# Latent attention: fp32r mask passes, stepwise maxima, strips for the sample queries, earlier turned outputs

### Which function is being tuned?

```python
def mla_prompt_attend(q_nope, q_rope, ckv, kr, w_uk, w_uv):      # 16 heads, 512 queries, causal
    k_nope = einsum('bsc,chd->bshd', ckv, w_uk);  v = einsum('bsc,chv->bshv', ckv, w_uv)
    s = (einsum('bqhd,bkhd->bhqk', qn, k_nope) + einsum('bqhr,bkr->bhqk', qr, kr)) * MLA_SCALE
    s = where(kpos <= qpos, s, -inf)
    o = einsum('bhqk,bkhv->bqhv', softmax(s), v)

def mla_sample_attend(...):                 # 8 sample rows, 2048 cached rows each, gathered by page
    q_lat = einsum('bthd,chd->bthc', q_nope, w_uk) * MLA_SCALE   # the query in latent form
    # per step of pages: s = q_lat.ckv + q_r.kr ; running maximum, sum and latent output
    o = einsum('bthc,chv->bthv', acc / l, w_uv)
# both: x = x + o.reshape(..., 1024) @ w_o
```

### What does the change do?

1. The mask product uses fp32r copies of the identity and the triangle, which ScalarE makes behind the second group of values.
2. Scores are made for query tiles 3, 0, 2, 1, and three semaphore steps let VectorE take maxima, and ScalarE exponentials, before the head's last block is there. The scaling of the maxima is three instructions in place of one.
3. The samples' latent queries: instead of 32 products with the weights as the stationary side and 8 moving columns, 16 products with 32 query columns stationary (the 24 columns behind the samples are not used), four of them in the four column strips, and 256 moving columns. ScalarE copies the result, TensorE turns it in 8 transposes between the second and third group of keys, and VectorE writes it to its place.
4. The turned outputs go in three steps of 12, 12 and 8 blocks. The first two stand in the last two slots, where no scores are left to make. ScalarE first copies them to SBUF. The normalisation of the sample output moves ahead of the last slot's read.
5. The first group of the output projection runs all its products over the first 260 columns, then over the other 260; each tile is waited for by itself, and the sample columns before the second half only.

```diff
@@ -184,17 +184,17 @@
     plan.step("smp qlat")
     for g in range(4):
         plan.step(("uk", g), 1)
+        if g == 1:
+            plan.step("smp qT")
     for g in range(2):
         plan.step(("uv", g), 2)
     plan.step(("att S", 0))
     for h in range(MH + 1):
-        if h + 1 < MH:
-            plan.step(("att S", h + 1))
+        plan.step(("att S", h + 1) if h + 1 < MH else ("att OT", h + 1 - MH))
         plan.step(("att TO", h))
     plan.step("smp T")
-    plan.step("att OT0")
+    plan.step(("att OT", 2))
     plan.step("smp O")
-    plan.step("att OT1")
     for g in range(4):
...
-    CKF = at("kv_latent", [P, 2, T], REGION + 33280)
+    QF = at("queries", [P, (MH + 2) * T], REGION)
+    Q = QF[:, 0:MH * T].rearrange("p (h t) -> p h t", h=MH)
+    CKF = QF[:, MH * T:].rearrange("p (c t) -> p c t", c=2)
+    QLW = at("sample_q_latent_rows", [P, 1024], REGION + 37440)
...
+    IDR = at("identity_r", [P, P], REGION + 59968, F32R)
+    NGR = at("negative_r", [P, P], REGION + 60480, F32R)
...
+    s_part, masks_done = sem("scores_block_full"), sem("masks_ready")
+    S_ORDER = (3, 0, 2, 1)
+    OT_TILES = [(0, 3), (3, 6), (6, 8)]
...
-        for h in range(MH):
-            for ct in range(2):
-                mm = nc.tensor.matmul(PS[:, b + ct, h * NS:(h + 1) * NS], WUKT[:, h, ct * P:(ct + 1) * P],
-                                      Q[0:NOPE, h, NP_:T], start=True, stop=True)
+        for hg in range(4):
+            for j in range(4):
+                h = 4 * hg + j
+                q = h * T + NP_
+                mm = nc.tensor.matmul(PS[32 * j:32 * j + 32, b + hg // 2, (hg % 2) * KVL:(hg % 2 + 1) * KVL],
+                                      QF[0:NOPE, q:q + 32], WUKT[:, h, :], start=True, stop=True)
         mm.then_inc(full(step), 1)
+
+        def latent_turns():
+            b = bank0("smp qT")
+            transposes("smp qT", [(PS[:, b + n // 4, (n % 4) * P:(n % 4 + 1) * P], QLW[:, n * P:(n + 1) * P]) for n in range(8)],
+                       [lambda: wait_free(pe, "smp qlat")])
...
-            wait_free(pe, "smp qlat")
+            wait_free(pe, "smp qT")
...
             e.gemm(pe, ("uk", g), 2, 2, lambda k: (CKH[:, k, :], CKL[:, k, :]), cols=NP_ // 2,
                    before_k=(lambda k: pe.wait_ge(ck_done, k + 1)) if g == 0 else None)
+            if g == 1:
+                latent_turns()
...
-            b = bank0(step)
-            for it in range(NTT):
+                pe.wait_ge(masks_done, 1)
+            b = bank0(step)
+            for it in S_ORDER:
                 n, (bank, col) = (it + 1) * P, s_place[it]
                 nc.tensor.matmul(PS[:, b + bank, col:col + n], Q[:, h, it * P:n], KTT[:, h, 0:n], start=True, stop=False)
-                mm = nc.tensor.matmul(PS[:, b + bank, col + it * P:col + n], IDENT, NEGM, start=False, stop=True)
-            mm.then_inc(full(step), 1)
+                mm = nc.tensor.matmul(PS[:, b + bank, col + it * P:col + n], IDR[:], NGR[:], start=False, stop=True)
+                if it:
+                    mm.then_inc(s_part if it > 1 else full(step), 1)
+
+        def out_transposes(v):
+            t0, t1 = OT_TILES[v]
+            b = bank0(("att OT", v))
+            transposes(("att OT", v), [(PS[:, b + t - t0, it * P:(it + 1) * P], Q[:, 2 * t, it * P:(it + 1) * P])
+                                       for t in range(t0, t1) for it in range(NTT)],
+                       [lambda: wait_free(pe, ("att TO", 2 * t1))])
...
         for h in range(MH + 1):
             if h + 1 < MH:
                 scores(h + 1)
+            else:
+                out_transposes(h + 1 - MH)
             if h:
                 sample_values(h - 1)
...
-        out_transposes(0)
+        out_transposes(2)
...
-        out_transposes(1)
-        for g in range(4):
-            e.gemm(pe, ("wo", g), 2, KD, e.x_rhs,
-                   before_k=(lambda k: pe.wait_ge(ol_done, 1) if k < 4 else wait_free(pe, "att OT1")) if g == 0 else None)
+        def wo_first():
+            step = ("wo", 0)
+            acquire(pe, step)
+            b0 = bank0(step)
+            for half in range(2):
+                cols = slice(half * TH, (half + 1) * TH)
+                if half:
+                    pe.wait_ge(ol_done, 4)
+                for k in range(KD):
+                    n = plan.first[step] + k // 2
+                    for m in range(2):
+                        if not half and m == 0:
+                            if k % 2 == 0:
+                                pe.wait_ge(e.w_split, n + 1)
+                            pe.wait_ge(ol_done, 1 if k < 3 else 2 if k < 6 else 3)
+                        j = 2 * (k % 2) + m
+                        wh, wl = (w[:, n % R, j * P:(j + 1) * P] for w in (e.WH, e.WL))
+                        for w, x, start, stop in ((wh, XH, k == 0, False), (wh, XL, False, False), (wl, XH, False, k == KD - 1)):
+                            mm = nc.tensor.matmul(PS[:, b0 + 2 * m + half, 0:TH], w, x[:, k, cols], start=start, stop=stop)
+                    if half and k % 2:
+                        mm.then_inc(e.w_used if k < KD - 1 else full(step), 1)
+
+        wo_first()
+        for g in range(1, 4):
+            e.gemm(pe, ("wo", g), 2, KD, e.x_rhs)
...
+        step = "smp qlat"
+        wait_full(act, step)
+        b = bank0(step)
+        nc.scalar.activation(QLW[:], PS[:, b:b + 2, :].rearrange("p a c -> p (a c)"), ACT.Copy).then_inc(free(step), 1)
         for g in range(4):
             a.splits(1)
         for g in range(2):
             step = ("uv", g)
             wait_full(act, step)
             b = bank0(step)
+            if g:
+                nc.scalar.activation(IDR[:], IDENT, ACT.Copy)
+                nc.scalar.activation(NGR[:], NEGM, ACT.Copy).then_inc(masks_done, 1)
             nc.scalar.activation(V[:, :, g * 512:(g + 1) * 512], PS[:, b:b + 4, :], ACT.Copy).then_inc(free(step), 1)
 
         def exps(h):
             step = ("att S", h)
-            act.wait_ge(mx_done, h + 1)
             if h >= 2:
                 wait_full(act, ("att TO", h - 2))
                 wait_free(act, ("att TO", h - 2))
             b = bank0(step)
-            for it in range(NTT):
+            for n, it in enumerate((3, 2, 0, 1)):
+                act.wait_ge(mx_done, 3 * h + (1, 2, 2, 3)[n])
                 n0, (bank, col) = block_of(it, 0) * P, s_place[it]
...
+        def turned_high(v):
+            t0, t1 = OT_TILES[v]
+            step = ("att OT", v)
+            wait_full(act, step)
+            b = bank0(step)
+            src = PS[:, b:b + t1 - t0, :]
+            if v < 2:
+                kept = Q[:, 2 * t0 + 1:2 * t1:2, 0:NP_]
+                nc.scalar.activation(kept, src, ACT.Copy).then_inc(free(step), 1)
+                wait_free(act, step)
+                src = kept
+            nc.scalar.activation(XH[:, t0:t1, 0:NP_], src, ACT.Copy).then_inc(oh_done, 1)
+
         exps(0)
         for h in range(MH + 1):
             if h + 1 < MH:
                 exps(h + 1)
+            else:
+                turned_high(h + 1 - MH)
             if h < NCK:
                 sample_exps(h)
             if 2 <= h < 2 + R:
                 a.splits(1)
-        for v in range(2):
-            step = f"att OT{v}"
-            wait_full(act, step)
-            b = bank0(step)
-            nc.scalar.activation(XH[:, 4 * v:4 * v + 4, 0:NP_], PS[:, b:b + 4, :], ACT.Copy).then_inc(oh_done, 1)
-            if v == 0:
-                wait_free(act, "smp O")
-                nc.scalar.activation(XH[:, :, NP_:T], OTS[:], ACT.Copy).then_inc(oh_done, 1)
+        turned_high(2)
+        wait_free(act, "smp O")
+        nc.scalar.activation(XH[:, :, NP_:T], OTS[:], ACT.Copy).then_inc(oh_done, 1)
...
-        step = "smp qlat"
-        wait_full(dve, step)
-        b = bank0(step)
-        for ct in range(2):
-            ins = nc.vector.tensor_copy(QLT[:, ct, :, 0:MH], PS[:, b + ct, 0:MH * NS].rearrange("p (h b) -> p b h", b=NS))
-        ins.then_inc(free(step), 1)
...
+        wait_full(dve, "smp qlat")
...
+            if g == 1:
+                step = "smp qT"
+                wait_full(dve, step)
+                b = bank0(step)
+                turned = PS[:, b:b + 2, :].rearrange("p a (g c j i) -> p c (a g) j i", g=2, c=2, j=4)
+                for ct in range(2):
+                    ins = nc.vector.tensor_copy(QLT[:, ct, :, 0:MH].rearrange("p b (g j) -> p g j b", g=4),
+                                                turned[:, ct, :, :, 0:NS])
+                ins.then_inc(free(step), 1)
...
         def maxima(h):
             step = ("att S", h)
-            wait_full(dve, step)
+            b = bank0(step)
             if h >= 2:
                 wait_free(dve, ("att S", h - 2))
-            b = bank0(step)
-            for it in range(NTT):
+            for it in S_ORDER:
                 bank, col = s_place[it]
+                if it == 1:
+                    wait_full(dve, step)
+                else:
```

(51 more changed lines are left out.)

### What did one profiled run look like?

How to read it: one execution, slowest core, us unless ns; L and a number is a source line. 1 busy time by engine, 2 the same in 40 slices (tenths; PEclk the granted TensorE clock), 3 DMA queues, 4 the chain that set the end, 5 groups by cost and what they waited for, 6 DMA issues and landing times.

```text
span 2420.7 us, 49208 instructions
## 1 busy us (share of the span) xinstructions
PE 2322.9 (96%) x19766; PEld 2258.1 (93%) x19766; DVE 1170.8 (48%) x1796; ACT 762.2 (31%) x1319; POOL 195.7 (8%) x232
## 2 busy tenths in 40 slices
PE   8999999889998899999999999999999989999997
PEld 8999999888787899999999999999988789999996
DVE  5444335765444535444345444335746635444434
ACT  4332323432223423332333233233223323322332
POOL 1000001132100000000000000001114400000000
PEclk9999999999998999999999999999999989999998
DMA  4233233222323222233332323334337712333332
GB/s 138 87 92 99 88 104 101 72 89 80 119 79 131 75 83 88 87 95 95 98 101 86 100 87 91 100 101 131 109 118 244 255 48 86 91 92 94 96 101 92
DMA packets 119473, 249.45 MB, mean 103 GB/s; under 512 B 15216, under 2 KB 15360, under 8 KB 118000
## 3 DMA queue, kind: packets, MB, share of 16 engines
q1 hardware_dynamic: 105408, 193.05, 26.7%
q0 software_dynamic: 13792, 54.43, 6.6%
q10 hardware_dynamic: 144, 0.09, 0.0%
HBM read 237.30 MB, written 9.95 MB: 102 GB/s over the span
## 4 chain that ended last, share of the span: by engine, by line
PE 69%; DVE 4%; issue 2%; ACT 1%; POOL 0%; POOLq 0%; DVEq 0%; ACTq 0%
PE psum L353 59%; PE psum L2095 1%; PE psum L2129 1%; DVE w_low L331 1%; PE psum L2121 1%; PE psum L1034 1%; PE psum L2065 1%; PE psum L2096 1%; PE psum L2039 1%; PE psum L2083 0%; PE psum L2004 0%; PE psum L370 0%; PE psum L1021 0%; DVE keys L2362 0%; PE psum L958 0%
## 5 line engine op out<-in xcount | busy, mean ns | idle before, releaser
L331 DVE TENSOR_TENSOR w_low<-w_raw,w_high 128x512 fp32r<-128x512 f32 x720 | 526.4, 751 | 655.1 <-ACT w_high L325 654.9
L353 PE MATMUL psum<-x_high,w_high 128*128 128x260 f32 x3872 | 786.6, 285 | 45.6 <-DVE w_low L331 18.9
L353 PE MATMUL psum<-x_low,w_high 128*128 128x260 f32 x3872 | 782.7, 284 | 0.0
L353 PE MATMUL psum<-x_high,w_low 128*128 128x260 f32 x3872 | 780.2, 283 | 0.0
L353 PEld LDWEIGHTS psum<-x_high,w_high 128*128 128x128 f32 x3872 | 599.0, 190 | 51.6 <-issue 17.0
L353 PEld LDWEIGHTS psum<-x_low,w_high 128*128 128x128 f32 x3872 | 603.0, 190 | 0.0
L353 PEld LDWEIGHTS psum<-x_high,w_low 128*128 128x128 f32 x3872 | 601.0, 190 | 0.0
L325 ACT ACTIVATE w_high<-w_raw 128x512 fp32r<-128x512 f32 x720 | 434.9, 623 | 515.1 <-PE psum L353 497.8
L353 PE MATMUL psum<-hidden_high,w_low 128*128 128x260 f32 x1408 | 284.0, 283 | 0.0
L353 PE MATMUL psum<-hidden_high,w_high 128*128 128x260 f32 x1408 | 283.2, 282 | 0.0
L353 PE MATMUL psum<-hidden_low,w_high 128*128 128x260 f32 x1408 | 282.9, 282 | 0.0
(11 more groups left out here) (344 smaller groups left out, 1760.8 us busy)
## 6 DMA issues: line engine op xcount, KB each, us to landing
w_raw<-in_weights_dram SPq DMA_DIRECT2D x720, 256.0 KB, 2.7
cache_pages<-in_cache_pages_dram POOLq DMA_DIRECT2D x128, 272.0 KB, 4.2
ret_sample_state<-in_state_ret_dram POOLq DMA_DIRECT2D x2, 2048.0 KB, 8.1
out_ret_s_dram<-ret_sample_state POOLq DMA_DIRECT2D x2, 2048.0 KB, 7.6
residual<-in_x_dram SPq DMA_DIRECT2D x4, 520.0 KB, 6.6
out_y_dram<-residual SPq DMA_DIRECT2D x8, 260.0 KB, 2.2
ssm_sample_state<-in_state_ssm_dram POOLq DMA_DIRECT2D x2, 1024.0 KB, 6.8
out_ssm_s_dram<-ssm_sample_state POOLq DMA_DIRECT2D x2, 1024.0 KB, 5.0
```

Of the source, the lines that this page charges most:

```text
L331: nc.vector.tensor_tensor(WL[:, slot, :], WRAW[:, slot, :], WH[:, slot, :].bitcast(F32), ALU.subtract).then_inc(w_split, 1)
L353: mm = nc.tensor.matmul(PS[:, b0 + 2 * m + half, 0:cols], w, x[:, half * cols:(half + 1) * cols], start=start, stop=stop)
```

### How fast was the old version?

| | before |
|---|---|
| median of 3 executions | 2424.82 us (2419.87 to 2424.89) |
| profiled execution | 2422.35 us, its span 2420.7 us |
| TensorE busy over the span | 2322.9 us (96%) |
| VectorE, ScalarE busy | 1170.8 us (48%), 762.2 us (31%) |
| mean granted TensorE clock | 0.981 of full speed |

### Faster or slower?

Change in run time: -1.1%.

The changed kernel takes 2397.75 us (2393.31 to 2398.48) beside 2424.71 us before: ratio 0.9891, with a 95% interval from 0.9877 to 0.9906. That is 27 us less, and the interval leaves 23 to 30.

A forecast was written before the change was run, and what follows sets the result against it. The prediction took TensorE to bound the kernel, for different reasons in three stretches. It summed 8 - 0.6 + 7 + 1 + 8.5 to about 24 us gained, forecasting 2401 us, range 2395 to 2410, with chance 0.93 of faster.

The forecast's parts named there:

- The mask as one fp32r pass: Attention slots: one pass in place of two leaves half the mask time, 0.45 us per head, 7 us over fifteen slots.
- VectorE leaves 0.6 us of room per slot: Attention slots: VectorE frees the sample values at 1851.45, they start at 1852.14, so up to 0.6 us can be used.
- Changing between fp32 and fp32r passes might stall TensorE: Masks: 0.24 us per change, eight per head, costs 31 us against 17 us gained, giving 2439 us; chance of slower 0.04.
- a narrow fp32r pass might be no cheaper: Masks: a 128-column pass costs no less than two fp32 passes, giving 2408 us; no chance of its own given.
- Maxima in steps: Attention slots: they only shorten ScalarE's wait, perhaps 1 us in the first slot.
- Strips for the latent queries: Ahead of the slots: about 1.8 us of products and 1 us of transposes in place of 10.56 us; 8 us gained.
- the key stage moved up by 9 us or more: Keys behind the latent queries: they start 9 us or more earlier, but VectorE paces them, so 8 us is counted.
- Making the fp32r masks: Behind the last value group: making these copies gives back about 0.6 us.
- The tail: Last slots to output projection: transposes go into waits, normalisation overlaps better, the projection starts about 8.5 us earlier.
- The projection's own passes stay the same: Output projection: its passes were to take the same time as before, no gain or loss.
- The projection needs only the first tiles to start: Output projection: it starts with the first output tiles and no sample output, part of the tail's 8.5 us.

### Why was the prediction right, and which of its terms were off?

The forecast was 2401 us (24 us less), in a range from 2395 to 2410 us, from gains of 8 us ahead of the slots, 7 us of mask passes, 1 us in the first slot and 8.5 us in the tail, less 0.6 us for the copies of the masks. Measured were 2397.75 us. The mechanisms held in the main; three terms were mis-sized, and in the slots and the tail nothing was put down for the clock. In the two traces the four terms came to 27.6 us in place of 24, and stretches that were to stay the same gave 3.6 us back. That the traces then differ by just 24.0 us is luck.

Parts were undone one at a time, in runs beside the kernel before, which took 2421.79 us there (2423.96 us beside the last two, on the projection's halves and on the transposes behind the keys). What a part is worth is given as the difference of two ratios to the kernel before, in us of 2422, and is uncertain by some 5 us.

The main cause of the measured outcome is that the serial work between the last attention slot and the output projection was taken into waits that TensorE had anyway: 24 of 32 transposes, and ScalarE's passes over what they turn. From the last sample values to the projection's first product it took 18.60 us before and takes 7.50 us after. With the first two sets of turned outputs put back behind the slots alone, 16.61 us were measured there, and the kernel took 2406.98 us, 10.7 us of the gain by the ratios. Next come the mask passes (6.8 us, net of their copies) and the strips for the latent queries (4.6 us by the timed runs, which don't tell it from nothing, and 6.2 us by the traces).

- **The mask as one fp32r pass: half the time per mask, 7 us over the slots.** Right. The scores of a head went from 3.14 to 2.65 us, 0.12 us per mask, and the slot from 8.68 to 8.19 us. With the mask alone back in fp32 the slot took 8.69 us and the kernel 2402.03 us. The argument that VectorE leaves 0.6 us of room per slot held too: 0.49 of it is used, and TensorE's passes still follow each other.
- **Changing between fp32 and fp32r passes might stall TensorE, up to a kernel of 2439 us; or a narrow fp32r pass might be no cheaper, 2408 us.** Neither showed. A head has eight such changes now and became shorter.
- **Maxima in steps: perhaps 1 us, in the first slot only.** Right in place. TensorE's wait there is 0.47 us in place of 2.11 us. With the maxima in one step again it was 2.10 us, and the kernel took 2396.10 us, which is not told apart from the changed one. The regular slots don't need the steps: they took 8.19 us without them too, though ScalarE waited long for the maxima (80.1 us in 14 waits before). Slots and first slot together gained 11.1 us in the traces where 8 us were forecast: 7.8 us are the 16 heads' masks, 1.6 us this wait, and 1.6 us a slot near the end that ran in part at half clock in the trace before, which is not shown to be the change's.
- **Strips for the latent queries: 8 us.** The first product was sized right, 1.93 us where 1.8 us was forecast, and the key stage moved up by 9 us or more: VectorE's first copies of keys start 4.99 us behind the first latent product, 15.09 us before. The term was too large: from the first latent product to the first value product 6.2 us were gained. The part that was left out is that the turned queries take a PSUM set between two groups of keys. TensorE waits 2.33 us for that, the third group of keys is copied 7.32 us behind the second where 3.43 us is the usual step, and the clock may fall behind the wait. Where it stayed up, in two other traces with the same strips, the stretch took 17.26 us, a gain of 7.5 us. Moving these transposes behind the keys only moved the wait (18.10 us for the stretch beside 18.58 us), and in that trace slowed the values behind it (14.92 us beside 12.08 us to the first scores). The Trainium skill, "TensorEngine Tiling (Array Packing)", section PSUM Bottleneck, warns that after a tiled product the copy out of PSUM may become what limits. The trace agrees in part: copies out of PSUM decide when the values start, but they are the four passes per group of keys (2.79 us), and ScalarE's copy of the tiled product's own result (1.03 us) holds up nothing.
- **Making the fp32r masks: 0.6 us given back.** It was 0.87 us (12.08 in place of 11.21 us from the first value product to the first scores).
- **The tail: 8.5 us.** Too small, 11.1 us were gained there. The forecast named transposes moved into waits, a better overlap of the normalisation and an earlier start of the projection, and no term for the clock. Before, the 20 value products of the last slot took 4.02 us and the 16 transposes of a set 3.62 us, at granted clocks of 0.56 and 0.50, where 0.50 is 1.2 GHz; after, 2.44 us and 1.47 us for 12. With the turned outputs back behind the slots alone they took 4.21 us, and 4.36 us for 24.
- **The projection's own passes stay the same.** This step failed in this trace: 1.5 us of the tail's gain was lost again in the projection's first group, which ran its first products at a granted clock of 0.50 (13.31 in place of 11.77 us to its first read). In four other traces with the turned outputs in the last slots it took 11.8 us.
- **The projection needs only the first tiles to start.** True and worth little: with its first group run as the others, it started 0.92 us later and the kernel took 2397.33 us, no difference that the runs can tell. What brings its start forward is the place of the transposes and of ScalarE's copies, not the halves.

What stays open is how the last microseconds divide. The parts undone one by one add up to 23.3 us (10.7 for the turned outputs, 6.8 for the masks, 4.6 for the strips and 1.2 for the steps, with nothing for the halves) beside 26.4 us for the whole, well within their uncertainty. The normalisation of the sample output, which also moved, was not tried alone; in the trace before TensorE waited 1.46 us for it, and no longer does. From the second last to the last sample values it takes 8.05 us after and took 9.67 us before, but with the turned outputs put back it was 8.05 us as well, with TensorE's wait of 2.35 us back: in the trace before, the clock had fallen behind that wait, so those 1.6 us are not shown to be the change's.

### What carries over to other kernels?

At the end of a pipelined loop, look for the waits that the missing first stage of the next round leaves, and put there what now stands serially behind the loop, its copies by other engines included; here that was worth 10.7 us, and the cheaper passes 6.8 us. Size a cheaper pass by the room that the next consumer has: here 0.49 us per slot could be had since VectorE was ready 0.7 us early. A product with 8 moving columns and wide weights may be better turned round (1.93 us in place of 10.56 us here), but then count the copy and the transposes that it takes, on the engine that paces the stage.

### What did the runs show of the hardware?

One fp32r pass with 128 moving columns took half the time of the two passes of plain fp32, also in an accumulation in which the other product is plain fp32: the four masks of a head were 0.49 us shorter, so that by this estimate one takes about 0.1 us, where two plain passes take 0.22 us. Narrower is not cheaper in proportion: the projection's fp32r passes with 260 moving columns are 0.12 us apart, hardly more.

The same instructions at the same place ran at either clock from one execution to the next. From the first key product to the first value product it took 16.71, 16.63 and 16.69 us in three traces in which the clock fell to half behind the wait of 2.33 us, and 15.40 us in two in which it stayed at 2.4 GHz behind the same wait. The first group of the output projection took 13.2 to 14.1 us or 11.8 us in the same way. Two such places would make 3 us of the 5 us by which the executions of the changed kernel differ (2393.31 to 2398.48 us); only one of these was profiled, so this is an estimate. The Trainium skill, "TensorE: Matmul & The Clock Gate", section What's actually happening, says that one kernel can show different numbers of matmuls at the lower clock in different runs; the traces agree. The old latent products, 64 narrow passes, are the strongest case: 10.56 us in one trace and 13.33 us in another. There the clock fell with no wait in between: in the trace before, TensorE was busy throughout, and the granted clock was 1.00 from 1765.2 to 1768.5 and 0.52 from 1768.5 to 1775.6.
